# Strassen's seven block products for two of every three unit pairs of a feed-forward input projection

## The diff under test

Of the 22 pairs the first 4 stay as they were. The other 18 are done in 6 turns of a loop, each of two pairs by Strassen's method (in Winograd's form, with shared sums) and one pair as before. A Strassen pair treats tokens (two halves of 256), contraction (two halves of 512) and gate and up columns as a 2x2 by 2x2 block product: seven products of 4 contraction blocks times 3 matmuls, on 256 tokens each. Four sums of the normalised input are made once on GpSimd and split once; for each Strassen pair VectorE makes four sums of the weights, which are split like weights, and seven sums of the products' outputs. Weights of Strassen pairs have their own raw tiles. Hidden values are kept unsplit, and are split in the down projection, into a ring of four. The diff, without the layout of the tiles and the declarations of the semaphores:

```diff
@@ -74,8 +74,13 @@
 U_UP = 43
 U_WO = 51
 U_FI = 59
-U_FO = 103
+CLASSIC = 4
+TURNS = (FT - CLASSIC) // 3
+U_MID = U_FI + 2 * CLASSIC
+U_FO = U_MID + 2 * TURNS
 N_UNITS = U_FO + FT
+TH = T // 2
+KH = KD // 2
 N_SHIFT = 15
 WO_ORDER = [2, 3, 0, 1]
 LAST = 3
...
@@ -761,6 +820,28 @@
                     pool.wait_ge(gmul_ready, 2 * i + j + 3)
                     pool.tensor_tensor(msum[:, j, :], gmul[:, j, 0, :], gmul[:, j, 1, :], ALU.add)\
                         .then_inc(msum_ready, 1)
+
+
+            first, second = slice(0, TH), slice(TH, T)
+
+            def h_raw(dst, kh, cols_):
+                ks = slice(KH * kh, KH * kh + KH)
+                pool.tensor_tensor(hsum[:, dst], hT_hi[:, ks, cols_].bitcast(F32), hT_lo[:, ks, cols_].bitcast(F32),
+                                   ALU.add).then_inc(hsum_ready, 1)
+
+            def h_comb(n, dst, a, b, op):
+                pool.wait_ge(hsum_ready, n)
+                pool.tensor_tensor(hsum[:, dst], hsum[:, a], hsum[:, b], op).then_inc(hsum_ready, 1)
+
+            pool.wait_ge(hlo_ready, KD + TT)
+            h_raw(0, 0, second)
+            h_raw(1, 1, second)
+            h_comb(2, 1, 0, 1, ALU.add)
+            h_raw(2, 0, first)
+            h_comb(4, 4, 1, 2, ALU.subtract)
+            h_comb(5, 0, 2, 0, ALU.subtract)
+            h_raw(3, 1, first)
+            h_comb(7, 3, 3, 4, ALU.subtract)
 
 
         @block.scalar
...
+                    act.wait_ge(wsum_ready, 4)
+                    act.wait_ge(w_used, U_MID)
+                    sums_hi(2)
+
+            def down_hi(k, r):
+                act.wait_ge(prod_ready, k + 3)
+                if not isinstance(k, int) or k >= NSPL:
+                    act.wait_ge(w_used, U_FO + k - NSPL + 1)
+                act.activation(hid_hi[:, r:r + 1, :], hid[:, bass.ds(k, 1), :], ACT.Copy).then_inc(acthi_ready, 1)
+                split_hi(U_FO + k, U_FO + 2 + r)
+
+            def seven_act(it, b):
+                s = 2 * it + b
+                if b:
+                    act.wait_ge(wsum_ready, 4 * s + 4)
+                    act.wait_ge(prod7_mm, 7 * s + 6)
+                    sums_hi(2)
+                    act.wait_ge(prod7_mm, 7 * s + 7)
+                else:
+                    act.wait_ge(w_used, U_MID + 2 * it)
+                comb_hi(3, wup[b][:, 512:1024], 512)
+                act.wait_ge(prod7_mm, 7 * s + 8)
+                act.activation(p1s[:], PS[:, 4 * b, 0:TH], ACT.Copy).then_inc(kept_ready, 1)
+                act.wait_ge(prod7_mm, 7 * s + 9)
+                act.wait_ge(prod_ready, 3 * it + 6 + b)
+                act.activation(p5s[:], PS[:, 4 * b + 1, 0:TH], ACT.Copy).then_inc(kept_ready, 1)
+                if b == 0:
+                    act.wait_ge(wsum_ready, 4 * s + 6)
+                    act.wait_ge(prod7_mm, 7 * s + 10)
+                    sums_hi(1)
+                act.wait_ge(prod7_mm, 7 * s + 11)
+                if b == 0:
+                    act.wait_ge(pair_loaded[1], 64 * it + 64)
+                    comb_hi(0, wgate[1])
+                else:
+                    mid_hi(it, 0, 0)
+                act.wait_ge(out_sum, 9 * s + 2)
+                act.activation(sgf[:, b, 0:TH], c11[:], ACT.Sigmoid).then_inc(sgf_ready, 1)
+                act.wait_ge(out_sum, 9 * s + 6)
+                act.activation(sgf[:, b, TH:T], c21[:], ACT.Sigmoid).then_inc(sgf_ready, 1)
+
+            def mid_act(it, last=False):
+                act.wait_ge(prod7_mm, 14 * it + 21)
+                mid_hi(it, 1, 3)
+                if last:
+                    down_hi(0, 0)
+                    down_hi(1, 1)
+                else:
+                    act.wait_ge(wsum_ready, 8 * it + 10)
+                    sums_hi(1)
+                act.wait_ge(w_used, U_MID + 2 * it + 1)
+                act.activation(sgf[:, 0, :], PS[:, 2, :], ACT.Sigmoid).then_inc(sgf_ready, 1)
+                if not last:
+                    act.wait_ge(pair_loaded[0], 64 * it + 128)
+                    comb_hi(0, wgate[0])
+                    act.wait_ge(wsum_ready, 8 * it + 12)
+                    sums_hi(2)
+
+            with act.Fori(0, TURNS - 1) as it:
+                seven_act(it, 0)
+                seven_act(it, 1)
+                mid_act(it)
+            seven_act(TURNS - 1, 0)
+            seven_act(TURNS - 1, 1)
+            mid_act(TURNS - 1, last=True)
+
+
+            act.wait_ge(w_used, U_FO)
+            for k in range(2, 4):
+                down_hi(k, k)
+            with act.Fori(1, FT // 4) as i:
                 for j in range(4):
-                    split_hi(U_FO + LEAD + 4 * i + j, U_FO + LEAD + j)
-            for u in range(U_FO + LEAD + (FT - LEAD) // 4 * 4, N_UNITS):
-                split_hi(u, u)
+                    down_hi(4 * i + j, j)
+            for k in range(FT // 4 * 4, FT):
+                down_hi(k, k % 4)
             act.activation(warm[:, 3:4], warm[:, 0:1], ACT.Sqrt)
             for n, t in enumerate(WO_ORDER[:-1]):
                 squares(x3, junk3, 2, n, (x3_ready, n + 1), t)
...
@@ -1457,6 +1626,7 @@
                 split_lo(U_WO + k + LEAD, U_WO + k + LEAD)
 
             dve.memset(ss[:, 0, 0:1], 0.0).then_inc(prod_ready, 2)
+            dve.memset(ss[:, 0, 1:2], 0.0).then_inc(prod7_mm, 7)
             dve.wait_ge(x_again, 16 * (TT + 1))
 
...
@@ -1497,30 +1667,139 @@
             tile_lo(3)
 
 
-            with dve.Fori(0, FT // 2) as i:
-                for j in range(2):
-                    u = U_FI + 4 * i + 2 * j
-                    f = U_FI + 2 * j
-                    k = 2 * i + j
-                    split_lo(u + LEAD, f + LEAD)
-                    dve.wait_ge(sgf_ready, k + 1)
-                    dve.tensor_tensor(gact[:, j, :], sgf[:, j, :], PS[:, 2 * j, :], ALU.mult).then_inc(gact_ready, 1)
-                    split_lo(u + 1 + LEAD, f + 1 + LEAD)
-                    dve.wait_ge(gact_ready, k + 1)
-                    dve.wait_ge(w_used, u + 2)
-                    dve.tensor_tensor(prod[:, j, :], gact[:, j, :], PS[:, 2 * j + 1, :], ALU.mult)\
-                       .then_inc(prod_ready, 1)
-                    dve.wait_ge(acthi_ready, k + 1)
-                    dve.tensor_tensor(act_lo[:, bass.ds(k, 1), :], prod[:, j:j + 1, :],
-                                      act_hi[:, bass.ds(k, 1), :].bitcast(F32), ALU.subtract)\
-                       .then_inc(actlo_ready, 1)
-
-
-            with dve.Fori(0, (FT - LEAD) // 4) as i:
+            def comb_lo(c, q, src, n=1024):
+                dve.wait_ge(comb_hi_ready, c)
+                dve.tensor_tensor(w_lo[:, q, 0:n], src, w_hi[:, q, 0:n].bitcast(F32), ALU.subtract)\
+                   .then_inc(comb_lo_ready, 1)
+
+            def sums_lo(c, q):
+                comb_lo(c, q, wsum[:, 2 * (q - 1):2 * q].rearrange("p a b -> p (a b)"))
+
+            def mid_lo(it, g, q):
+                s = (U_MID + g) % NRAW
+                dve.wait_ge(w_hi_ready, U_MID + 2 * it + g + 1)
+                dve.tensor_tensor(w_lo[:, q, :], wraw[:, s, :], w_hi[:, q, :].bitcast(F32), ALU.subtract)\
+                   .then_inc(w_lo_ready, 1)
+
+            def weight_sums(s, b, turn, g1=None, g2=None):
+                b11, b21 = wgate[b][:, 0:512], wgate[b][:, 512:1024]
+                b12, b22 = wup[b][:, 0:512], wup[b][:, 512:1024]
+                dve.wait_ge(pair_loaded[b], 64 * turn + 64)
+                if g1 is not None:
+                    dve.wait_ge(comb_lo_ready, g1)
+                dve.tensor_tensor(wsum[:, 0], b12, b11, ALU.subtract).then_inc(wsum_ready, 1)
+                dve.wait_ge(wsum_ready, 4 * s + 1)
+                dve.tensor_tensor(wsum[:, 1], b22, wsum[:, 0], ALU.subtract).then_inc(wsum_ready, 1)
+                if g2 is not None:
+                    dve.wait_ge(comb_lo_ready, g2)
+                dve.tensor_tensor(wsum[:, 2], b22, b12, ALU.subtract).then_inc(wsum_ready, 1)
+                dve.wait_ge(wsum_ready, 4 * s + 2)
+                dve.tensor_tensor(wsum[:, 3], wsum[:, 1], b21, ALU.subtract).then_inc(wsum_ready, 1)
+
+            for k in range(CLASSIC):
+                u = U_FI + 2 * k
+                j = k % 2
+                if u + LEAD < U_MID:
+                    split_lo(u + LEAD, u + LEAD)
+                dve.wait_ge(sgf_ready, k + 1)
+                dve.tensor_tensor(gact[:, j, :], sgf[:, j, :], PS[:, 2 * k, :], ALU.mult).then_inc(gact_ready, 1)
+                if u + 1 + LEAD < U_MID:
+                    split_lo(u + 1 + LEAD, u + 1 + LEAD)
+                if k == 2:
+                    for n, src in enumerate((1, 4, 0, 3)):
+                        dve.wait_ge(hS_hi_ready, n + 1)
+                        dve.tensor_tensor(hS[:, n, 1], hsum[:, src], hS[:, n, 0].bitcast(F32), ALU.subtract)\
+                           .then_inc(hS_lo_ready, 1)
+                    weight_sums(0, 0, 0)
+                if k == 3:
+                    sums_lo(1, 1)
+                    comb_lo(2, 0, wgate[0])
+                dve.wait_ge(gact_ready, k + 1)
```

(270 more changed lines are left out.)

3 lines of the change are left out of this document (removed).

## The program it belongs to

```python
SEQ = 512
D_MODEL = 1024
FFN_HIDDEN = 2816
...
    x = x + mixed @ w_o[l]
    h = rms_norm(x, norm_ffn_g[l])
    g_ff, u_ff = _split(h @ w_ffn_in[l], [FFN_HIDDEN, FFN_HIDDEN])
    x = x + (jax.nn.silu(g_ff) * u_ff) @ w_ffn_out[l]
return rms_norm(x, norm_final_g)
```

## Where the time went without the edit

| what | value |
|---|---|
| time, median of 3 executions | 843.53 us (842.65 to 844.53) |
| the profiled execution's own time | 844.85 us |
| its span | 843.1 us |
| TensorE matmul busy | 821.6 us, 97% of the span |
| VectorE busy | 412.7 us, 49% |
| ScalarE busy | 333.8 us, 40% |
| GpSimd busy | 117.2 us, 14% |
| chain that ended last | TensorE 90%, VectorE 5%, ScalarE 3% |
| granted TensorE clock, mean | 0.996 |

### Its profile

The page is one execution under the profiler, slowest core; times in us unless marked ns, Lnnn a source line. Parts: engine busy times, 40 slices in busy tenths (PEclk is TensorE's granted clock), DMA queues, the critical chain, the costliest instruction groups (busy, mean ns, idle before and its releaser), DMA issues.

```text
span 843.1 us, 12875 instructions
## 1 busy us (share of the span) xinstructions
PE 821.6 (97%) x4985; PEld 656.8 (78%) x4985; DVE 412.7 (49%) x599; ACT 333.8 (40%) x511; POOL 117.2 (14%) x124
## 2 busy tenths in 40 slices
PE   5999999999999999999999999999999999999997
PEld 4667777787877777768888898888888888888885
DVE  5469859554454545455743744434444444222224
ACT  6567431233325433445432553333333444222223
POOL 3053880222242110101310000000000000000000
PEclk9999999999999999999999999999999999999999
DMA  6512250511142222123363133333333332222222
GB/s 195 140 52 74 65 161 26 138 41 51 47 143 89 76 76 75 51 76 101 100 225 100 36 114 100 100 100 100 100 100 100 99 96 85 98 96 100 100 75 100
DMA packets 122574, 80.03 MB, mean 95 GB/s; under 512 B 15057, under 2 KB 110338, under 8 KB 122530
## 3 DMA queue, kind: packets, MB, share of 16 engines
q1 hardware_dynamic: 122194, 79.13, 31.4%
q10 hardware_dynamic: 144, 0.26, 0.1%
q0 software_dynamic: 192, 0.02, 0.0%
HBM read 74.15 MB, written 5.24 MB: 94 GB/s over the span
## 4 chain that ended last, share of the span: by engine, by line
PE 90%; DVE 5%; ACT 3%; issue 1%; DMA 0%; POOL 0%; ACTq 0%; POOLq 0%; DVEq 0%
PE PS L1568 26%; PE PS L1569 25%; PE PS L1570 25%; PE PS L1664 2%; PE PS L1928 1%; PE PS L1939 1%; PE PS L1951 1%; PE PS L1763 1%; DVE sq L1217 1%; DVE w_lo L1143 1%; PE PS L1859 1%; PE PS L1764 1%; PE PS L1598 1%; PE PS L1707 1%; PE PS L1737 1%
## 5 line engine op out<-in xcount | busy, mean ns | idle before, releaser
L1568 PE MATMUL PS<-hT_hi,w_hi 128*128 128x512 f32 (+2 forms) x688 | 271.4, 395 | 4.0 <-DVE hT_lo L1167 1.9
L1569 PE MATMUL PS<-hT_lo,w_hi 128*128 128x512 f32 (+2 forms) x688 | 263.8, 383 | 0.0
L1570 PE MATMUL PS<-hT_hi,w_lo 128*128 128x512 f32 (+2 forms) x688 | 263.8, 383 | 0.0
L1143 DVE TENSOR_TENSOR w_lo<-wraw,w_hi 128x1024 fp32r<-128x1024 f32 (+1 forms) x125 | 164.5, 1317 | 149.8 <-ACT w_hi L776 147.4
L776 ACT ACTIVATE w_hi<-wraw 128x1024 fp32r<-128x1024 f32 (+1 forms) x125 | 131.2, 1050 | 128.8 <-PE PS L1570 106.4
L1568 PEld LDWEIGHTS PS<-hT_hi,w_hi 128*128 128x128 f32 (+1 forms) x688 | 129.0, 187 | 38.0 <-issue 10.2
L1570 PEld LDWEIGHTS PS<-hT_hi,w_lo 128*128 128x128 f32 (+1 forms) x688 | 129.1, 188 | 26.5
L1569 PEld LDWEIGHTS PS<-hT_lo,w_hi 128*128 128x128 f32 (+1 forms) x688 | 129.2, 188 | 24.8 <-issue 1.0
L1568 PE MATMUL PS<-w_hi,act_hi 128*128 128x512 f32 x176 | 68.5, 389 | 0.0
L1569 PE MATMUL PS<-w_lo,act_hi 128*128 128x512 f32 x176 | 68.5, 389 | 0.0
L1570 PE MATMUL PS<-w_hi,act_lo 128*128 128x512 f32 x176 | 68.5, 389 | 0.0
(11 more groups left out here) (253 smaller groups left out, 1056.7 us busy)
## 6 DMA issues: line engine op xcount, KB each, us to landing
wraw<-in_w_ffn_in_dram SPq DMA_DIRECT2D x88, 256.0 KB, 3.0
wraw<-in_w_in_dram SPq DMA_DIRECT2D x82, 256.0 KB, 3.1
wraw<-in_w_ffn_out_dram SPq DMA_DIRECT2D x44, 256.0 KB, 2.8
wraw<-in_w_o_dram SPq DMA_DIRECT2D x16, 256.0 KB, 3.0
xt<-in_x_dram SPq DMA_DIRECT2D x4, 512.0 KB, 5.1
qk_scratch<-stage SPq DMA_DIRECT2D x8, 256.0 KB, 3.1
qkT<-qk_scratch SPq DMA_DIRECT2D x4, 512.0 KB, 4.5
wraw<-in_w_up_a_dram SPq DMA_DIRECT2D x8, 256.0 KB, 2.9
```

The costliest lines, as they stand in the source:

```text
L1143: dve.tensor_tensor(w_lo[:, q, 0:n], wraw[:, s, 0:n], w_hi[:, q, 0:n].bitcast(F32), ALU.subtract)\
L1568: pe.matmul(out_, a_hi, b_hi, start=start, stop=False)
L1569: pe.matmul(out_, a_hi, b_lo, start=False, stop=False)
L1570: return pe.matmul(out_, a_lo, b_hi, start=False, stop=stop)
```

## Expected

The prediction took TensorE to bound the input projection, with VectorE making it wait in second Strassen pairs: 843.5 - 8.1 (TensorE's gain) + 5.5 (waiting), about 841 us; predicted 841.0 us, range 835 to 849.

## Timing with the edit

Change in run time: -1.0%.

The kernel with the change takes 834.49 us (median of 5, 833.03 to 835.59) against 843.53 us before (842.65 to 844.79): 0.9895 of the time before, 95% interval 0.988 to 0.991, so 9 us faster.

A forecast was written before the change was run, and what follows sets the result against it.

The forecast's parts named there:

- TensorE bounds the stage: Feed-forward input projection: TensorE sets the pace, busy in all of a 40 us stretch, VectorE for 16.9 us of it.
- An eighth of the arithmetic goes, but narrow matmuls give a part of it back: Strassen pairs: 84 matmuls of 256 columns at 0.120 us take 10.1 us against 10.8, saving only 0.67 us a pair.
- The size of TensorE's gain, 8.1 us: Input projection: 0.67 us saved per Strassen pair, 8.1 us over 12 pairs, all the change can win on TensorE.
- A loss of 5.5 us because TensorE waits for VectorE: Second Strassen pair of a turn: TensorE waits for the first output sum, 0.9 us a turn, 5.5 us in six.
- The strongest way to the other side, 851 us with VectorE at 33.5 us a turn: Gaps of 0.1 us and more between some forty dependent VectorE instructions make a turn 33.5 us; chance of slower 0.33.
- ScalarE and the down projection have room: ScalarE has room (sigmoid 0.60 us); the down projection's slack covers one more split per unit.

## Afterwards

### Why the prediction was wrong: what VectorE's work cost, and what a matmul cost

The main cause of the result is the time of TensorE's matmuls. An ordinary pair of units is 48 matmuls of 512 columns and takes 10.88 us; a Strassen pair is 84 of 256 columns and takes 10.09. Twelve such pairs give 9.5 us, which is what the stage lost (288.1 to 278.6 us, from the first matmul of the output projection to the first of the down projection), and the time fell by 9.0 us, from 843.53 to 834.49. With 4 Strassen pairs instead of 12 the stage was 3.2 us shorter, so the gain goes by pairs; the move of the splits into the down projection, which lasts 119.0 us either way, gave nothing.

Point by point:

**TensorE bounds the stage: right.** It is busy in every slice of the loop, before and after.

**An eighth of the arithmetic goes, but narrow matmuls give a part of it back: right in kind.** An eighth of 10.88 us would be 1.36 us a pair; 0.79 remained, where 0.67 was forecast. In the kernel before, with each matmul of the loop cut in two and nothing else changed, a pair took 0.64 us longer and the kernel 12.1 us.

**The size of TensorE's gain, 8.1 us: too small, 9.5 us measured.** The prediction divided a stretch of 40 us by the 178 matmuls that the view by stretch counts, 0.224 us each. That count includes matmuls that reach over an edge, and each lasts 0.39 us, nearly two steps. From start to start they are 0.2267 us apart (21.76 us for 96); the quotient itself is 0.2247 and was put down as 0.224. One per cent on each wide matmul is 0.12 us a pair, 1.4 us over twelve: a gain that is a small difference of two large terms needs both from start to start.

**A loss of 5.5 us because TensorE waits for VectorE: wrong, it was zero.** This is the step that put the forecast at 841 us; without it the sum would have been 835.4. A turn of the loop is two Strassen pairs and an ordinary one. The prediction let VectorE need 11.6 us for a Strassen pair against TensorE's 10.1, so that it falls behind by 1.5 us in each, and put in 0.9 us of waiting for a turn without showing how that follows. It named the right place, the second Strassen pair, where the sixth product waits for the first sum of outputs, which stands in VectorE's order behind the splits and the weight sums. What it left out is the lead that VectorE has. In the first Strassen pair of a turn this sum can start as soon as the third product has ended. The timelines of VectorE and of TensorE with the change, in the second turn, show the sum and the start of the sixth product:

```profile
555.09 0.42 DVE L1738 TENSOR_TENSOR u2s<-p1s,PS 128x256 f32<-128x256 f32 x1 [0.29 <-PE PS L1849]
```

```profile
557.77 0.28 PE L1847 MATMUL PS<-hT_hi,w_hi 128*128 128x256 f32 x1
```

The sum ended at 555.51 us, 2.26 us before the product. In the second Strassen pair it ended at 567.07 us, and the product was due at 567.85. From the end of one sum to the end of the next VectorE took 11.56 us, and TensorE 10.08 from one sixth product to the next. So VectorE did fall behind by 1.48 us, but that used up lead and made no wait: 0.78 us were left. In the ordinary pair VectorE caught up, and in four of the six turns the lead was 2.26 us; it was 1.15 us in the first, of which 0.49 were left, and in the last, which makes no weight sums, 2.19 us were left. Two more results of VectorE came as close in the second turn: the splits of the weights with which the second Strassen pair and the ordinary pair begin ended 0.78 us before TensorE's first matmul on them. The timeline of VectorE over the place of the second sum:

```profile
565.46 0.68 DVE L1695 TENSOR_TENSOR wsum<-pair_a 128x512 f32<-128x512 f32 x1
566.06 0.68 DVE L1697 TENSOR_TENSOR wsum<-wsum,pair_a 128x512 f32<-128x512 f32 x1
566.66 0.41 DVE L1738 TENSOR_TENSOR u2s<-p1s,PS 128x256 f32<-128x256 f32 x1
567.00 0.41 DVE L1742 TENSOR_TENSOR c<-p1s,PS 128x256 f32<-128x256 f32 x1
568.05 0.42 DVE L1745 TENSOR_TENSOR vs<-u2s,PS 128x256 f32<-128x256 f32 x1 [0.65 <-PE PS L1849]
```

The lengths were estimated well (0.42 us for 256 columns, 0.41 to 0.43 measured; the 40 operations of a turn add up to 26.9 us, where 27.1 were forecast), but they do not simply add up: one operation starts 0.60 us after another of 0.68, and 0.34 us after one of 0.41. Successive operations overlap by about 0.08 us, where the prediction feared gaps of 0.1, so the 40 occupy 24.6 of a turn's 31.06 us. From VectorE's last wait for TensorE in the first Strassen pair, at 557.97 us, to the start of the second sum 8.69 us passed, while the lengths add up to 9.48. Put end to end they would have had the second sum end at 567.86 us, just when the product was due (an estimate from these lengths). So the overlaps kept the room of 0.78 us, but their absence would not have made 0.9 us of waiting. That the forecast of 1.5 us behind came so close is in part luck: between the starts of the two sums the lengths add up to 11.54 us and 11.57 passed, as the overlaps and VectorE's own waits cancel. The Trainium skill, "VectorE: DVE Perf Modes", section "The DRAIN you can't avoid", says of successive operations that "A next op that is not held starts earlier"; the trace agrees, with 0.34 us from start to start against a length of 0.41.

Two runs bear out the room and the place. With one VectorE operation of 0.60 us put ahead of the second sum in five turns the kernel took 832.86 us, 0.9881 of the time before against 0.9895 without it, so no more within the noise. With four, 2.4 us, it took 843.80, 0.9998 of the time before, and TensorE stood still for 8.7 us in five gaps that end with that sum, 1.7 us in each turn but the first: 2.4 less 1.7 is the room, 0.7. So the danger was real, but where 0.9 us of waiting was forecast for a turn, 0.5 to 0.8 us were to spare.

**The strongest way to the other side, 851 us with VectorE at 33.5 us a turn: did not come.** The operations overlapped where gaps were feared, and a turn took 31.06 us.

**ScalarE and the down projection have room: right.** Neither is waited for: TensorE has no gap over 0.24 us between starts in the loop, and the down projection kept its length.

The Trainium skill, "TensorE: Matmul & The Clock Gate", section "Back-to-back issue gap", gives columns / 2.4 + 2.5 ns at the high clock as the gap of a single matmul in isolation, 216 and 109 ns for the two widths here, by which twelve pairs would win about 14 us (an estimate). The measurements, 227 and 120 ns at a granted clock of 1.00, differ and decide: the trace's own narrow matmuls were the right thing to cost by.

### What to carry to other kernels

Strassen's method saves an eighth of the matmuls' columns, but it halves their width, and where a fixed part comes with each matmul (here 2 x 0.120 - 0.227 = 0.013 us), a good part of the eighth goes: 0.57 of 1.36 us here. Cost both forms from start to start over many instructions, never by a busy sum or by a count in a stretch that includes overlapping ones. For an engine that works off the path, look for the one result that the bounding engine waits for and measure how long before it is needed it ends, at each place where it is waited for and in the first turn too. Falling behind becomes a wait only when the lead is used up: 1.48 us behind cost nothing here, with a lead of 2.26. A mean share of busy time shows neither the room nor the danger, since one operation of 0.6 us in a turn cost nothing that could be measured and four ate the whole gain.

### What the runs showed of the hardware

A VectorE operation with two operands in SBUF did not run beside a GpSimd operation that had begun before it. Of four equal splits of the input sums, three took 1.21 to 1.22 us and one 3.42 us; the view by tile (least, median and largest length), and GpSimd's timeline, whose operation of 3.42 us began at 505.03 us, ahead of the long one at 506.12:

```profile
L1711 DVE TENSOR_TENSOR hS<-hsum,hS x4: 1210/1217/3423, 505.0 to 510.6; 128x1024 fp32r<-128x1024 f32 x4
```

```profile
505.03 3.42 POOL L834 TENSOR_TENSOR hsum<-hsum 128x1024 f32<-128x1024 f32 x1
```

The long split ended at 509.55 us, 1.10 us after the GpSimd operation. Another case lies 10 us earlier, a split of weights that took 1.99 us (the timelines of VectorE and of GpSimd):

```profile
494.82 1.99 DVE L1312 TENSOR_TENSOR w_lo<-wraw,w_hi 128x1024 fp32r<-128x1024 f32 x1 [0.75 <-ACT w_hi L857]
```

```profile
492.33 3.39 POOL L829 TENSOR_TENSOR hsum<-hT_hi,hT_lo 128x1024 f32<-128x1024 f32 x1
```

It ended at 496.81 us, 1.09 us after that GpSimd operation. Two more splits, which took 1.81 and 2.69 us, ended 1.08 us after the GpSimd operation that they met. So each looks as if it had waited for the GpSimd operation to end and then run at its usual pace, as splits otherwise start 1.14 us apart. The split that began at 504.98 us, just ahead of GpSimd's operation at 505.03, took 1.22. The Trainium skill, "SBUF — State Buffer", section "Who interferes with whom", says that a VectorE instruction with two SBUF inputs contends with a GpSimd instruction that reads SBUF; the trace agrees with 3.42 against 1.22 us. It cost nothing here, as TensorE still had ordinary units to do.

An operation that needs the result of the one just before it, and waits for its semaphore, does not overlap: the last multiplication of a Strassen pair began 0.18 us after the end of the one it needs, and the second weight sum 0.03 us after the end of the first, where independent ones begin 0.08 us ahead of it.
